# Preset bias rows loaded singly, the first ahead of the ninth chunk, and buffers cleared in eight pieces

## What was changed

`bias_bc` is loaded as before in four transfers of 256 KB. The one for group 2 is now issued ahead of chunk 8's load, the other three stay behind chunk 9's; each has a semaphore of its own, and each `preset_v` waits for its own row instead of the first one waiting for all four. GpSimd clears the eight buffers 10 to 17 with eight memsets instead of one; the last four of them wait for the arrival of chunk 0.

```diff
--- before.py
+++ after.py
@@ -84,6 +84,8 @@
 FIRST = 10
 
 PAIRS_AFTER = 6
+PRESETS_AT = 8
+CLEAR_LATER = 14
 PAIRS_IN = (CHUNKS - FIRST) // 2
 PAIRS_EARLY = (HELD_BACK - FIRST) // 2
 RING = 5
@@ -332,7 +334,7 @@
         win_done = sem("win_done")
         pool_cleared = sem("pool_cleared")
         out_bias_in = sem("out_bias_in")
-        bias_bc_in = sem("bias_bc_in")
+        bias_bc_in = [sem(f"bias_bc_in{g}") for g in range(PRESET, V_GROUPS)]
         bias_set = sem("bias_set")
         first_piece_mm = sem("first_piece_mm")
         gain1_in = sem("gain1_in")
@@ -400,6 +402,10 @@
 
         @block.sync
         def _(sp):
+            def load_preset(g):
+                sp.dma_start(bias_bc[:, g - PRESET, :], a["bias_rows"][ROW_V + g].partition_broadcast(P)).then_inc(
+                    bias_bc_in[g - PRESET], DONE)
+
             sp.dma_start(x[:], a["x_win"]).then_inc(x_in[0], DONE)
             sp.dma_start(ident[:], a["ident"]).then_inc(ident_in, DONE)
             sp.dma_start(gain_cols[:], a["gain_cols"]).then_inc(gain_cols_in, DONE)
@@ -410,11 +416,12 @@
                     sp.dma_start(pair_at[:], a["pair_at"]).then_inc(pair_at_in, DONE)
                     sp.dma_start(bias_rows[:], a["bias_rows"]).then_inc(bias_rows_in, DONE)
                     sp.dma_start(token_sum[:], a["token_sum"]).then_inc(token_sum_in, DONE)
+                if n == PRESETS_AT:
+                    load_preset(PRESET)
                 sp.dma_start(raw[:, n, :], a["stream"][n]).then_inc(raw_in[n], DONE)
 
-            for g in range(PRESET, V_GROUPS):
-                sp.dma_start(bias_bc[:, g - PRESET, :], a["bias_rows"][ROW_V + g].partition_broadcast(P)).then_inc(
-                    bias_bc_in, DONE)
+            for g in range(PRESET + 1, V_GROUPS):
+                load_preset(g)
             sp.wait_ge(ssq_done, HALVES)
             for half in range(HALVES):
                 sp.dma_start(h[:, half_cut(half)], a["bias_rows"][ROW_OUT + half].partition_broadcast(P)).then_inc(
@@ -514,11 +521,15 @@
 
             pool.memset(tail[:], 0.0).then_inc(tail_set, 1)
 
-            pool.memset(raw[:, FIRST:RAW, :], 0.0).then_inc(pool_cleared, 1)
+            for n in range(FIRST, CLEAR_LATER):
+                pool.memset(raw[:, n, :], 0.0).then_inc(pool_cleared, 1)
+            pool.wait_ge(raw_in[0], DONE)
+            for n in range(CLEAR_LATER, RAW):
+                pool.memset(raw[:, n, :], 0.0).then_inc(pool_cleared, 1)
             pool.wait_ge(pair_at_in, DONE)
             nc.gpsimd.tensor_copy(pair_row[:], pair_at[:]).then_inc(pair_row_done, 1)
             pool.wait_ge(pair_row_done, 1)
-            pool.wait_ge(pool_cleared, 1)
+            pool.wait_ge(pool_cleared, RAW - FIRST)
             pool.wait_ge(raw_in[PAIRS_AFTER], DONE)
             for k in range(PAIRS_EARLY):
                 pair(k)
@@ -650,6 +661,7 @@
 
                 bank = 4 + 2 * (g % 2)
                 act.wait_ge(v_gelu, 2 * (g - 1))
+                act.wait_ge(bias_bc_in[g - PRESET], DONE)
                 nc.scalar.activation(ps[:, bank, :], bias_bc[:, g - PRESET, :], ACT.Copy)
                 for j in range(2):
                     rows = slice(j * EXT, (j + 1) * EXT)
@@ -678,8 +690,6 @@
                     nc.scalar.preload_act_table(ACT.Gelu)
                 if i and i % PER_GROUP == 0:
                     gelu_v(i // PER_GROUP - 1)
-                    if i == PER_GROUP:
-                        act.wait_ge(bias_bc_in, (V_GROUPS - PRESET) * DONE)
                     if i // PER_GROUP + 1 < V_GROUPS:
                         preset_v(i // PER_GROUP + 1)
             for i in range(PER_GROUP * V_GROUPS):
```

## What the kernel has to compute

```python
def gmlp_mixer(h, w_in, b_in, ln_g, ln_b, w_s, b_s, w_out, b_out):
    z = jax.nn.gelu(h @ w_in + b_in, approximate=False)
    u, v = jnp.split(z, 2, axis=-1)
    v = layernorm(v, ln_g, ln_b)
    ...
    sv = jnp.einsum('gij,bnjgc->bnigc', w, v) + b_s.T[:, :, None]
    return (u * sv) @ w_out + b_out

def reference(x, ...):
    for layer in range(DEPTH):
        h = rmsnorm(x, norm_mix_g[layer])
        x = x + (gmlp_mixer(h, ...) if layer % 2 == 0 else swa_mixer(h, ...))
        h = rmsnorm(x, norm_ffn_g[layer])
        x = x + peer_ffn(h, ...)      # scores, top 16 of each head, gather of u and v rows
    return rmsnorm(x, norm_out_g)
```

## Where the time went without the edit

| what | value |
| --- | --- |
| time, median of 3 | 720.21 us (717.36 to 723.89) |
| the profiled execution | 716.97 us, span of its slowest core 714.4 us |
| spans of cores 0 to 7 | 714.4, 650.7, 709.7, 651.9, 714.1, 651.2, 712.7, 653.4 us |
| granted TensorE clock of cores 0 and 1 | 0.926 and 0.955 |
| TensorE, VectorE busy (page) | 591.7 us (83%), 526.0 us (74%) |
| ScalarE, GpSimd busy (page) | 204.7 us (29%), 313.7 us (44%) |
| DMA | 279.26 MB, mean 391 GB/s |
| chain that ended last, by engine (page) | PE 34%, DMA 30%, DVE 22%, issue 8%, ACT 2% |
| its part in transfers of `bias_bc` (page) | 3% |

### One profiled run, no edit

One profiled execution on the slowest core, in us unless ns is written; L12 is line 12 of the kernel. 1 busy time (PEld: TensorE's weight loads), 2 busy tenths in 40 slices (PEclk: granted clock), 3 DMA queues, 4 the chain that ended last, 5 costly groups with the idle time before them and its releaser, 6 DMA issues.

```text
span 714.1 us, 7119 instructions; the slowest of 8 cores (650.7 to 714.4 us)
## 1 busy us (share of the span) xinstructions
PE 591.7 (83%) x2112; PEld 286.8 (40%) x2112; DVE 526.0 (74%) x1236; ACT 204.7 (29%) x446; POOL 313.7 (44%) x265
## 2 busy tenths in 40 slices
PE   8989999996999989788787877878996776676677
PEld 4667776775465534233222222223553231101112
DVE  5466979988968788696968778656246879787565
ACT  5386687652031313011020202001233030202001
POOL 4423442333534455454553634446224456644340
PEclk9989999999899999999999999999999796757658
DMA  8999899998999999999999999999988999999995
GB/s 265 327 381 377 339 359 374 320 362 311 415 422 420 422 420 422 420 424 419 423 420 423 419 424 418 424 419 418 419 336 318 424 421 421 423 419 423 421 423 208
DMA packets 44037, 279.26 MB, mean 391 GB/s; under 512 B 5792, under 2 KB 6304, under 8 KB 12640
## 3 DMA queue, kind: packets, MB, share of 16 engines
q0 software_dynamic: 36800, 261.37, 90.1%
q1 hardware_dynamic: 7200, 17.45, 7.2%
HBM read 278.54 MB, written 0.26 MB: 390 GB/s over the span
## 4 chain that ended last, share of the span: by engine, by line
PE 34%; DMA 30%; DVE 22%; issue 8%; ACT 2%; SPq 2%; POOL 1%; DVEq 0%; POOLq 0%; ACTq 0%
DMA uv<-experts,expert 25%; PE ps L1439 9%; DVE gain L971 6%; DMA bias_bc<-bias_rows 3%; PE ps L1445 3%; PE ps L1225 3%; PE ps L1226 3%; PE ps L1227 3%; DVE w_lo L796 2%; PE ps L1334 2%; DMA uv<-experts,expert_uv 2%; PE ps L1261 2%; DVE diag L992 2%; PE ps L1377 2%; PE ps L1232 1%
## 5 line engine op out<-in xcount | busy, mean ns | idle before, releaser
L509 POOL DMA_INDIRECT uv<-experts,expert x186 | 223.1, 1199 | 240.5 <-PE ps L1439 143.6
L1439 PE MATMUL ps<-uv,diag 128*128 128x512 f32 x512 | 248.7, 616 | 55.7 <-DVE diag L992 54.6
L971 DVE CUSTOM_DVE_ANT_0 gain<-uv,h_sb 128x1024 f32<-128x1024 f32 x192 | 234.6, 1222 | 55.3 <-DMA uv<-experts,expert 55.1
L1439 PEld LDWEIGHTS ps<-uv,diag 128*128 128x128 f32 x512 | 90.7, 192 | 196.2 <-DVE diag L992 128.0
L607 ACT ACTIVATE act_v<-dot 128x1 f32<-128x1 f32 x192 | 38.9, 202 | 360.2 <-DVE dot L971 356.3
L1445 PE MATMUL ps<-uv,diag 128*64 128x512 f32 x256 | 95.9, 848 | 44.8 <-DVE diag L992 38.3
L487 POOL DMA_INDIRECT raw<-pairs,pair_row x57 | 69.2, 1213 | 122.3 <-DVE w_lo L796 48.5
L796 DVE TENSOR_TENSOR w_lo<-raw,w_hi 128x1024 fp32r<-128x1024 f32 x72 | 85.4, 1219 | 28.0 <-ACT w_hi L555 27.1
L555 ACT ACTIVATE w_hi<-raw 128x1024 fp32r<-128x1024 f32 x72 | 75.1, 1061 | 22.1 <-PE ps L1227 15.5
L992 DVE TENSOR_SCALAR diag<-ident,act_v,gate 128x128 f32<-128x128 f32 x128 | 45.1, 352 | 34.1 <-ACT act_v L607 33.8
L1445 PEld LDWEIGHTS ps<-uv,diag 128*64 128x64 f32 x256 | 16.1, 170 | 117.9 <-DVE diag L992 103.4
(11 more groups left out here) (239 smaller groups left out, 577.9 us busy)
## 6 DMA issues: line engine op xcount, KB each, us to landing
raw<-stream SPq DMA_DIRECT2D x10, 512.0 KB, 9.8
gb<-ln_gb SPq DMA_DIRECT2D x8, 384.0 KB, 8.1
uv<-experts,expert POOLq DMA_INDIRECT x186, 16.4
keys<-keys SPq DMA_DIRECT2D x2, 1024.0 KB, 9.1
bias_bc<-bias_rows SPq DMA_DIRECT2D x4, 256.0 KB
raw<-pairs,pair_row POOLq DMA_INDIRECT x57, 9.6
ws_rows<-ws_rows SPq DMA_DIRECT2D x1, 768.0 KB, 17.8
x_sb<-x_win SPq DMA_DIRECT2D x1, 512.0 KB, 4.2
```

The lines of the kernel that those rows point to most:

```text
L509: pool.indirect_dma_start(uv[:, n % UV, :], None, a[f"experts{layer}"], bass.IndirectOffsetOnAxis(expert[:, s:s + 1], 0), bounds_check=EXP ...
L971: nc.vector.tensor_tensor_reduce(gain[:], uv[:, r, 0:D], h[:], 1.0, 0.0, ALU.mult, ALU.add, dot[:, s:s + 1]).then_inc(dot_done, 1)
L1439: mm = nc.tensor.matmul(ps[:, ACC + half, :], diag[:, at_diag, :], uv[:, r, D + half * HALF:D + (half + 1) * HALF], start=s == 0, stop=last)
```

## Measured

Faster: a run takes 0.61% less time than it did.

| kernel | median us (runs) | ratio to before, 95% interval |
| --- | --- | --- |
| before | 717.63 (16) | |
| after | 713.0 (16) | 0.9939 (0.9919 to 0.9959) |

What follows compares the result with a forecast made beforehand. Some 30 to 40 us in, the kernel was taken as bound by one wait, ScalarE's for the last bias row. 3.3 us idle plus 1.8 us slow products gave 5.1 off 720.2: predicted 715.2 us, range 710.5 to 720.5.

Steps and rivals of the forecast that it cites:

- The idle time: TensorE ahead of group 2: with its own early row the preset runs in time, so the whole 3.3 us wait goes.
- The clock: Behind the gap in group 2: about nine products at 0.43 instead of 0.23 us, some 1.8 us an unbroken TensorE saves.
- Passing it on: After group 2: TensorE has no gap through the v groups, so the shift reaches the expert gathers, which start and end earlier.
- The first 30 us: Clearing in pieces frees VectorE early, near 1 us, hidden as TensorE's first groups wait for chunks 4 to 7; put at 0.
- the place in the queue: Group 2's row, own semaphore, issued ahead of chunk 8: preset runs 31.8 to about 33.1 us; chunks 8, 9 delayed under 1 us.
- the 37 us forecast: The other three bias rows, behind chunk 9, are still in by about 37 us, ahead of their presets.

## Looking back

### Why the prediction came out nearly right, and which of its steps did not hold

**The cause.** The kernel gained because ScalarE, in its fifth step of the v projection, no longer waits for the last of four bias rows of 256 KB, and TensorE behind it no longer for ScalarE. With this part of the change alone the kernel took 712.49 us against 717.42, ratio 0.9916 (0.9882 to 0.9949); with the clearing in eight pieces alone the ratio was 0.9983 (0.9947 to 1.0019). Before, the waits of ScalarE and TensorE were these on core 4, from the view of the tile `bias_bc`:

```profile
  DMA bias_bc<-bias_rows: 5.4, 1
...
  PE ps L1225: 3.8, 1
```

**The idle time, forecast at 3.3 us.** The mechanism held. The size was read from core 0. TensorE's idle time was 3.31, 1.32, 3.82 and 2.46 us on cores 0, 2, 4 and 6, mean 2.7, and nothing on the odd cores. All of it went. Only even cores set the time (709.7 to 714.4 us before, odd ones 650.7 to 653.4), so that the odd ones had nothing to gain cost nothing. Another execution, with the clearing alone changed, had 6.85 us on core 2: the wait is as long as the fourth row happens to be late.

**The clock, forecast at 1.8 us: the size came out, the reason did not.** The prediction priced what lies behind the gap by TensorE's clock alone: about nine products at 0.43 us instead of 0.23 us. From its first product to its first `hT_ext` product group 2 took 7.39, 7.41, 8.13 and 7.42 us on cores 0, 2, 4 and 6 before and 5.88 or 5.89 us after, 1.7 us less on average, so the number looks right. But on cores 2 and 6 there was no lower clock. The rows below are from the table by stretches of the kernel before, core 0, core 2 and core 4 (columns: stretch, length, busy us of PE, PEld, DVE, ACT and POOL with instruction counts, granted clock, share of the DMA engines, GB/s):

```profile
30.00:40.00 10.00, 6.69 (x51) 4.40 (x47) 0.85 (x1) 4.10 (x8) 3.50 (x4) 0.92 1.01 420
40.00:50.00 10.00, 10.00 (x56) 6.86 (x56) 9.59 (x14) 8.72 (x14) 1.21 (x2) 0.91 0.98 376
```

```profile
30.00:40.00 10.00, 7.75 (x54) 4.79 (x50) 3.18 (x5) 6.42 (x10) 3.14 (x4) 1.00 1.02 422
40.00:50.00 10.00, 9.78 (x58) 7.07 (x59) 8.05 (x10) 8.62 (x15) 2.79 (x2) 1.00 1.00 370
```

```profile
38.00:42.00 4.00, 4.00 (x10) 3.09 (x10) 2.95 (x5) 4.00 (x5) 0.00 (x0) 0.50 1.01 426
```

Of the two levels of TensorE's clock (1.2 and 2.4 GHz) core 4 ran these 4 us at the lower, core 0 a part of its two stretches. Core 2 ran nothing at it, nor did core 6, whose granted clock is 1.00 in both stretches too. The clock had stayed up behind the gaps of 1.32 and 2.46 us and fallen behind those of 3.31 and 3.82 us. After the change it is 1.00 between 30 and 50 us on all four cores. What lengthened group 2 on core 2 stands in the timeline of the kernel before:

```profile
35.73 3.91 ACT L555 ACTIVATE w_hi<-raw 128x1024 fp32r<-128x1024 f32 x4
...
36.82 1.23 DVE L796 TENSOR_TENSOR w_lo<-raw,w_hi 128x1024 fp32r<-128x1024 f32 x1 [9.30 <-ACT w_hi L555]
...
38.10 0.50 PE L1225 MATMUL ps<-w_hi,hT_hi 128*128 128x512 f32 x1 [0.69 <-DVE w_lo L796]
...
40.22 0.50 PE L1225 MATMUL ps<-w_hi,hT_hi 128*128 128x512 f32 x1 [0.46 <-DVE w_lo L796]
```

`w_hi` and `w_lo` are the two parts into which each weight chunk is split before TensorE can take it. ScalarE, held by the bias row, began `w_hi` of the next chunk only when the preset was written, VectorE `w_lo` behind it, and TensorE waited for `w_lo` ahead of the group's second and third chunk. After the change ScalarE begins that `w_hi` on core 2 at 33.09 us, the group starts at 34.64 us, and TensorE doesn't wait. Before the change the third chunk's products began 4.46 us behind the group's first on cores 0, 2 and 6 alike, after it 2.94 us. On core 0 the lower clock came on top of this and cost nothing more:

```profile
41.28 3.48 DVE L796 TENSOR_TENSOR w_lo<-raw,w_hi 128x1024 fp32r<-128x1024 f32 x3
...
42.54 0.50 PE L1225 MATMUL ps<-w_hi,hT_hi 128*128 128x512 f32 x1
```

The first of these three `w_lo`, some 1.2 us long, is done at about 42.5 us, when TensorE takes it up; a faster TensorE would have waited. Only core 4 paid for the clock: its `w_lo` for the third chunk was done 4.4 us behind the group's start, but after twelve slow products TensorE took it up only 5.29 us behind it, and the group took 0.7 us longer than those of the other cores.

So the prediction put the late splitting (`w_hi` and `w_lo` behind the held ScalarE) at nothing, and it was 1.5 us on every even core; the clock, put at 1.8 us, was 0.7 us on one core of four, 0.2 us on average. That the two sum to the 1.7 us is luck. This is read from timelines: no run changed one without the other. Together with the idle time the gap was worth 2.7 + 1.7 = 4.4 us.

**Passing it on.** The prediction said that a shift at group 2 is handed on through the v groups to the gathers and the end. It held. When the first preset was made to wait for two further rows, group 2 started 6.5 us later on the even cores, their first gather 7.1 us later, their span was 7.4 us longer, and the time ratio was 1.0115 (1.0043 to 1.0187). In the profiled execution of the change the first gathers are 3.5 us earlier and the spans 2.3 us shorter, with the bias part alone 3.8 and 4.3 us; one execution of each doesn't tell whether the gathers keep a part, and the times say 4.4 us of 717.6 us.

**The first 30 us, put at zero.** The clearing in pieces was given no net effect, and by itself it measured none. Its local effect is as read: VectorE's 128x128 operation took 0.28 us instead of 1.29 us. It is hidden since the groups 0 and 1 wait for chunks: the chain that ended last, on core 4 after the change, has in this stretch a transfer of a chunk and then the making of `hT_ext`:

```profile
8.79 13.76 DMA raw<-stream
22.57 1.07 ACT w_hi L566
...
24.81 0.56 DVE ext_rstd L1037
25.39 1.64 DVE hT_ext L1042 x8
27.07 3.67 PE ps L1271 x32
```

In the profiled executions group 0's Gelu started 1.0 us later on the even cores after the change (mean 31.65 against 30.64 us). So the balance there is: 2.7 us of idle time and 1.7 us of a shorter group 2 gained, 1.0 us lost ahead of it, and 3.5 us won at the first gather (sum 3.4). Whether the 1.0 us belongs to the change isn't settled: with one part or the other alone it was 0.7 and 1.3 us, and with each row's own semaphore but no early place and one memset 30.97, 30.75, 30.75 and 33.23 us, a mean again 0.8 us later. But in the kernel before with a longer wait, whose edit comes behind this Gelu, it was 0.6 us later too (32.01, 30.53, 31.75 and 30.47 us, mean 31.19), so a good part of the 1.0 us comes about without either part of the change.

**A second step that failed: the place in the queue.** The prediction explained the end of the wait by the row's own semaphore together with its issue ahead of chunk 8. The early place wasn't needed. With all four rows behind chunk 9 as before and only a semaphore for each row, core 0 wrote its first preset at 31.87 us without a wait, and the kernel took 712.71 us, ratio 0.9932 (0.9892 to 0.9973), within the intervals of the whole change (0.9939) and of the bias part (0.9916). The first row had been there in time all along; only the fourth was late. These are the four issues on core 0 before, and their times to landing, from the view of the tile `bias_bc`:

```profile
L416 SPq DMA_DIRECT2D bias_bc<-bias_rows x4: 647/782/957, 11.5 to 13.8; - x4
...
DMA to landing us min/median/max: 15.5/15.8/22.9
```

Three rows took 15.5 to 15.8 us and were in by 29 us; the fourth, issued at 13.8 us, took 22.9 and landed at 36.7 us. From 22 us on GpSimd's pair gathers moved beside it. Between 22 and 36 us on core 0 before, by queue (q0 GpSimd's, q1 SyncE's: MB, share of the engines' busy time):

```profile
q1 hardware_dynamic: 973, 2.10, 50.3%
q0 software_dynamic: 368, 2.74, 47.4%
```

SyncE's queue, with the last rows and its other loads in it, shares the engines' time half and half with gathers issued later. The Trainium skill, page "DMA: Bandwidth & Descriptors", section "Queues, rings and completion order", says that each DMA engine takes turns between the queues that have work, a packet at a time; the trace agrees in so far as both queues moved data in this stretch, with 50.3% and 47.4% of the busy time; the turns themselves it doesn't show. That the gathers are what made the fourth row late fits these rows and was not tested. After the change the last row landed at 37.9 and 39.3 us on cores 4 and 6, a little behind the 37 us forecast; on core 6 the last preset is written at 55.7 us, so it cost nothing.

**The total.** Forecast were 5.1 us less, measured 4.4 (2.9 to 5.8). The forecast of 715.2 us started from a median of three runs, 720.21 us; sixteen runs put the kernel before at 717.63 us. Between the medians the gain is 4.6 us. The difference of 2.2 us between 715.2 and the 713.0 us measured is that start (2.6 us too high) less the 0.5 us by which the gain of the medians falls short, and 0.1 us of rounding (720.21 less 5.1 is 715.1); it is not a missed effect.

### What to carry to other kernels

When one wait covers several transfers and the first consumer needs only one of them, give each its own semaphore before moving any load: here that alone gave the gain, and the wait's length was the fate of the last transfer. A gap in TensorE's work costs more than its own length: here the group behind gaps of 1.3 to 3.8 us took another 1.5 to 2.3 us. Ask for each cause in turn. The engine that was held also makes TensorE's next operands late (1.5 us on every core here), and the clock may fall (0.7 us more, on one core). Look at the granted clock and at the waits inside the group before one of them gets the price, read it on all the cores that set the time, and check by lengthening the wait that a microsecond there reaches the end.

### What the runs showed of the hardware that was not expected

While the one memset of 6.93 us ran on GpSimd, VectorE's tensor-by-scalar operation (`rstd_diag`) was held until the memset ended, whenever it had begun. These are cores 0 and 1 of the kernel before, and core 0 with the bias part alone:

```profile
1.27 6.93 POOL L517 MEMSET raw<- 128x8192 f32 x1
6.99 1.29 DVE L849 TENSOR_SCALAR rstd_diag<-ident,rstd 128x128 f32<-128x128 f32 x1
```

```profile
7.87 0.42 DVE L849 TENSOR_SCALAR rstd_diag<-ident,rstd 128x128 f32<-128x128 f32 x1
```

```profile
6.37 1.92 DVE L855 TENSOR_SCALAR rstd_diag<-ident,rstd 128x128 f32<-128x128 f32 x1
```

All three end at 8.28 or 8.29 us (start plus length), just behind the memset's end at 8.20 or 8.21 us. So it is on 31 of the 32 cores of the four profiled kernels with one memset; on the one left the operation began at 8.46 us, behind the memset, and took 0.29 us. A memset of 0.95 us held it too, where it fell on it. With the clearing in pieces alone, core 1:

```profile
7.13 3.70 POOL L522 MEMSET raw<- 128x1024 f32 x4 [2.24 <-DMA raw<-stream]
7.41 0.75 DVE L854 TENSOR_SCALAR rstd_diag<-ident,rstd 128x128 f32<-128x128 f32 x1
```

It ends at 8.16 us, just behind the first of the four pieces (8.08 us). The tensor-by-tensor operation `w_lo` was not held. Core 0 of the kernel after:

```profile
8.30 3.62 POOL L528 MEMSET raw<- 128x1024 f32 x4 [3.41 <-DMA raw<-stream]
...
9.37 1.23 DVE L806 TENSOR_TENSOR w_lo<-raw,w_hi 128x1024 fp32r<-128x1024 f32 x1
```

It reads two tensors in the middle of four memsets and takes 1.23 us, as it does with GpSimd idle (1.22 us at 12.11 us in the kernel before). The Trainium skill, page "GPSIMD Engine Reference", section "8. Key points", has GpSimd contend both with VectorE's instructions in a 2-port mode and with those of two SBUF inputs. For the first the trace fits, if `rstd_diag` is such an instruction, which no row says; for the second it shows no cost beside a memset, and the measurement decides.
